# Five gate weight corrections per mixer moved from VectorE to GpSimd

## The edit

GpSimd writes WL of gate units 6, 8, 10, 12 and 14 of both mixers. It takes them in order: for each it waits until the low half before it is counted and until its own high half is there. VectorE skips these five. Before each low half that follows one of them (7, 9, 11, 13, 15) it waits until GpSimd's is counted, which keeps the count in order. GpSimd's queue has these five ahead of its wait for the end of the recurrent branch, its loads of the normalisation rows and its merge additions.

```diff
+POOL_GATES = (6, 8, 10, 12, 14)
...
                 pool.wait_ge(sem("shift_done"), L + 1)
                 nc.gpsimd.memset(G[:, 16:24, :], 0.0).then_inc(sem("grams_cleared"), 1)
+                for j in POOL_GATES:
+                    u = U0[f"mix{L}"] + N_PROJ + j
+                    pool.wait_ge(sem("wl_ready"), split_value(u - 1))
+                    pool.wait_ge(sem("wh_ready"), split_value(u))
+                    nc.gpsimd.tensor_tensor(wlo(u), raw(u), whi(u).bitcast(fp32), ALU.subtract).then_inc(sem("wl_ready"), 1)
                 pool.wait_ge(sem("rwkv_done"), L + 1)
                 rows("mix", L, 0)
...
                     for j in GATES_DONE[BEHIND[slot]] if slot in BEHIND else ():
+                        if j + 2 in POOL_GATES:
+                            continue
+                        if j + 1 in POOL_GATES:
+                            dve.wait_ge(sem("wl_ready"), split_value(gates + j + 1))
                         low(gates + j + 2)
```

## The program it belongs to

```python
def mixer_block(x, w_in, ..., gate_bias, w_branch, w_out):
    ...
    p_swa, p_rwkv, p_fox, p_dsa, p_gate = split_cols(x @ w_in, IN_GROUPS)
    o_swa = swa_branch(*split_cols(p_swa, SWA_SPLITS), sinks)
    o_rwkv = rwkv7_branch(p_rwkv, mu, w0, w_up, a0, a_up, g_up, k_k, k_a, r_k, gn_g, gn_b)
    o_fox = fox_branch(*split_cols(p_fox, FOX_SPLITS), f_bias)
    o_dsa = dsa_branch(*split_cols(p_dsa, DSA_SPLITS))
    gates = jax.nn.sigmoid(p_gate.reshape(B, S, N_BRANCHES, D_MODEL) + gate_bias)
    ...
        merged = merged + gates[:, :, i] * (o @ w)
```

## The kernel as it stood

| | before |
|---|---|
| time of the profiled execution | 2261.72 us |
| span of its profile | 2259.9 us |
| PE busy | 2172.0 us (96%) |
| DVE busy | 1544.7 us (68%) |
| ACT busy | 1245.6 us (55%) |
| POOL (GpSimd) busy | 58.8 us (3%), 61 instructions |
| chain of waits that ended last | PE 82%, DVE 8%, ACT 5%, issue 3% |
| first mixer, 98 to 266 us: PE / DVE / ACT / POOL busy | 160.57 / 116.76 / 81.32 / 1.10 us |

### Its profile

One profiled execution on the slowest core, in us unless ns is written; L12 is line 12 of the kernel. 1 busy time (PEld: TensorE's weight loads), 2 busy tenths in 40 slices (PEclk: granted clock), 3 DMA queues, 4 the chain that ended last, 5 costly groups with the idle time before them and its releaser, 6 DMA issues.

```text
span 2259.9 us, 36722 instructions
## 1 busy us (share of the span) xinstructions
PE 2172.0 (96%) x14655; PEld 1907.9 (84%) x14655; DVE 1544.7 (68%) x2063; ACT 1245.6 (55%) x1792; POOL 58.8 (3%) x61
## 2 busy tenths in 40 slices
PE   8999999999999999999999998989899999999999
PEld 8987888888988888888888886978788889887887
DVE  6658687767658686776778888766577455565774
ACT  5536656556436644554467776556565354465652
POOL 0000030000000030000000000000000000000000
PEclk9999999999999999999999999999999999999999
DMA  8424366675424359667599998524366643444664
GB/s 261 146 73 132 115 200 192 189 259 164 135 76 131 113 186 242 186 187 195 173 306 337 332 333 295 163 97 165 94 186 187 236 149 124 142 150 112 187 190 144
DMA packets 428088, 411.47 MB, mean 182 GB/s; under 512 B 21232, under 2 KB 392176, under 8 KB 426528
## 3 DMA queue, kind: packets, MB, share of 16 engines
q1 hardware_dynamic: 424208, 391.39, 55.8%
q0 software_dynamic: 3728, 17.96, 2.2%
HBM read 404.06 MB, written 5.24 MB: 181 GB/s over the span
## 4 chain that ended last, share of the span: by engine, by line
PE 82%; DVE 8%; ACT 5%; issue 3%; DMA 1%; POOL 0%; SPq 0%; DVEq 0%; ACTq 0%; POOLq 0%
PE bank L1460 15%; PE bank L1059 12%; PE bank L1463 8%; PE bank L863 5%; PE bank L1643 4%; PE bank L1254 4%; PE bank L1566 4%; PE bank L1665 3%; PE bank L866 3%; DVE WL L2672 2%; PE bank L1646 2%; PE bank L1258 2%; ACT WH L1941 2%; PE bank L987 2%; PE bank L1005 1%
## 5 line engine op out<-in xcount | busy, mean ns | idle before, releaser
L2672 DVE TENSOR_TENSOR WL<-RAW,WH 128x2048 fp32r<-128x2048 f32 (+1 forms) x290 | 657.3, 2269 | 340.2 <-ACT WH L1941 336.5
L1941 ACT ACTIVATE WH<-RAW 128x2048 fp32r<-128x2048 f32 (+2 forms) x289 | 545.7, 1889 | 148.6 <-PE bank L1059 102.2
L1460 PE MATMUL bank<-XTB,WH 128*128 128x512 f32 x1312 | 329.8, 393 | 2.2 <-ACT WH L1941 2.2
L1460 PEld LDWEIGHTS bank<-XTB,WH 128*128 128x128 f32 x1312 | 236.8, 189 | 44.7 <-issue 2.3
L1463 PEld LDWEIGHTS bank<-XTB,WL 128*128 128x128 f32 x1248 | 170.3, 190 | 12.2
L1463 PE MATMUL bank<-XTB,WL 128*128 128x256 f32 x1248 | 174.0, 282 | 0.0
L1254 PE MATMUL bank<-XTB,WH 128*128 128x256 f32 x1024 | 142.8, 289 | 3.4 <-ACT WH L1941 2.2
L1254 PEld LDWEIGHTS bank<-XTB,WH 128*128 128x128 f32 x1024 | 129.0, 192 | 10.7 <-issue 3.3
L2285 ACT ACTIVATE WK<-bank 128x256 f32<-128x256 f32 x132 | 43.4, 381 | 149.8 <-PE bank L1463 135.1
L863 PE MATMUL bank<-XTB,WH 128*128 128x256 f32 x896 | 118.9, 286 | 0.0
L863 PEld LDWEIGHTS bank<-XTB,WH 128*128 128x128 f32 x896 | 111.9, 192 | 2.4 <-issue 2.3
(11 more groups left out here) (578 smaller groups left out, 4043.2 us busy)
## 6 DMA issues: line engine op xcount, KB each, us to landing
RAW<-in_exp_w SPq DMA_DIRECT2D x144, 512.0 KB, 5.4
XRAW<-in_exp_w SPq DMA_DIRECT2D x112, 512.0 KB, 5.4
RAW<-in_w_in SPq DMA_DIRECT2D x105, 512.0 KB, 4.7
RAW<-in_ffn_w_gu SPq DMA_DIRECT2D x88, 512.0 KB, 4.9
RAW<-in_ffn_w SPq DMA_DIRECT2D x66, 512.0 KB, 4.5
RAW<-in_ffn_w_down SPq DMA_DIRECT2D x44, 512.0 KB, 4.4
RAW<-in_xa_w_kv SPq DMA_DIRECT2D x32, 512.0 KB, 4.5
RAW<-in_od_w_in SPq DMA_DIRECT2D x24, 512.0 KB, 4.5
```

The costliest lines, as they stand in the source:

```text
L1460: mm(dst[:, :], wh[:, k, e * P:(e + 1) * P], XTB[:, :, k, :], start=(k == 0), stop=False)
L1941: av(whi(u), raw(u), ACT.Copy).then_inc(sem("wh_ready"), 1)
L2672: v.tensor_tensor(wlo(u), raw(u), whi(u).bitcast(fp32), ALU.subtract).then_inc(sem("wl_ready"), 1)
```

## On the chip

The kernel needs nearly the same time, 0.35% more.

The changed kernel takes 2271.16 us (median of 6 runs, 2265.38 to 2273.35), the kernel before 2263.49 us on the same chips; the ratio is 1.0035 with a 95% interval of 1.0025 to 1.0045. So the change made the kernel 0.35% slower, about 8 us. The profiled execution took 2269.75 us, with a span of 2268.0 us.

What follows compares the result with a forecast made beforehand. TensorE was taken to set the pace, busy 160.57 of 168 us. Per mixer -3.4 + 1.1 + 1.4 = -0.9 us, about -2 us for two, less some slowing, gave 2262 us, range 2257 to 2270.

Steps and rivals of the forecast that it cites:

- its 3.4 us of waits for VectorE: First third of each mixer's attention: TensorE waits 3.1 us for normalised scores and 0.3 us for a low half; all go.
- GpSimd needs 4.8 us for a unit: GpSimd's low half of 2048 columns: estimated 4.8 us, bounded above by 5.2 us, from 512-column additions of 1.28 to 1.30 us.
- Units 6 and 14 come 1.1 and 1.4 us late: GpSimd's low halves reach TensorE 1.1 and 1.4 us late per mixer; units 8, 10 and 12 should just fit.
- Some slowing where both engines read SBUF together: VectorE and GpSimd reading SBUF together: an unsized deduction from the gain; one addition took 3.34 us beside VectorE's work.
- The other side: GpSimd needs 7 us or more per unit beside VectorE: +5 us per mixer, 2273 us; slower by over 0.2%: 0.22.

## Afterwards

### Why the prediction was wrong

It forecast 2262 us, no change to speak of, with a range of 2257 to 2270 us and a chance of 0.22 for slower by over 0.2%. The kernel takes 2271.16 us, 0.35% more than the 2263.49 us before.

**The main cause** is one meeting of two instructions per mixer. GpSimd's subtraction of gate unit 8 (the low half of one streamed piece of the weights, 4.53 us, two SBUF inputs) starts 1.2 us before a VectorE operation on two columns whose two inputs are both in SBUF. That operation takes 0.16 us alone and 3.31 us here, ending with GpSimd's to 0.02 us. TensorE stands 3.71 us for the attention scores behind it, then runs at a granted clock of 0.62 in a window of 8 us and loses 2.5 us more: 6.2 us in the first mixer. The second has the same wait of 3.71 us, a clock of 0.79 in such a window behind it, and loses 1.5 us more: 5.2 us. With unit 8 alone on GpSimd the kernel took 2270.72 us against 2261.25 us before, a ratio of 1.0043; with all five units on GpSimd but unit 8 started behind that operation, 2264.4 us (1.0014); with unit 8 in eight short instructions, 2263.7 us (1.0009, not told from 1). Giving unit 8 back to VectorE and leaving the other four on GpSimd did not help: VectorE's timing shifted, unit 10 met another operation with two SBUF inputs (0.43 us alone, 4.55 us there), and the kernel took 2276.1 us.

The Trainium skill, page "SBUF — State Buffer", section "Who interferes with whom", describes this: GpSimd's read port is VectorE's second one, a VectorE instruction with two SBUF inputs contends with a GpSimd instruction that reads SBUF, and whoever issues first keeps the pair for the whole instruction. The trace agrees: 3.31 us and 4.55 us with two SBUF inputs, 0.42 to 0.69 us as ever with one or with PSUM, and at most 0.49 us of hold when GpSimd's instruction is cut in eight.

Point by point:

- *TensorE sets the pace, so only its 3.4 us of waits for VectorE can be won, and all of them go.* Nearly right: three of the four waits, 2.8 us, vanished from the changed kernel. The fourth, 0.57 us, became the wait of 3.71 us, and where unit 8 started later it was there again with 0.57 us, so relief alone would have won 2.8 us.
- *GpSimd needs 4.8 us for a unit, an estimate from four additions of 512 columns less their fixed cost.* Right: 4.53 to 4.74 us in all ten. The page "GPSIMD Engine Reference" of the Trainium skill, section "Elementwise — side-by-side cycle accounting", has 4497 ns for an addition of 2048 columns; the trace agrees.
- *Units 6 and 14 come 1.1 and 1.4 us late, the others fit.* Right: 0.94 and 1.16 us, no other.
- *Some slowing where both engines read SBUF together.* This is the step that failed. I took one addition of GpSimd's that lasted 3.34 us in place of 1.30 us beside VectorE's work as a small tax, gave it no number in the sum, and did not turn it round: VectorE can be held just as well, for as long as GpSimd's instruction lasts. It cost 3.7 us of TensorE's time per mixer and 1.5 to 2.5 us of slow matmuls behind that, and at unit 6 it gave back about 2.2 us of the 2.3 us by which VectorE had been relieved (2.91 us in place of 0.69 us for one multiplication).
- *Left out: the clock.* A wait of TensorE was priced at its own length. Behind each wait of 2.9 us or more for scores in the first mixer the clock fell (0.62 in the changed kernel, 0.67 with unit 8 given back, 0.79 with unit 8 alone on GpSimd, in the window of 8 us there). In the kernel before, with waits up to 1.76 us, and in the two kernels with unit 8 started later or cut in eight, with waits up to 1.41 us, it did not fall right there. The Trainium skill, "TensorE: Matmul & The Clock Gate", section "What's actually happening", has the array at 1.2 GHz when it has been idle and at 2.4 GHz when busy; the trace agrees, with sixteen 256-column matmuls at 3.78 us in place of 2.18 us after a wait of 2.94 us.
- *The other side: GpSimd needs 7 us or more for a unit, and the time is 2273 us.* The time came near it by luck, the reason did not hold: no subtraction took over 4.75 us.

The trace of the kernel before already shows both directions at GpSimd's addition of 3.34 us, the second of the two in the first line here (start us, us):

```profile
301.58 4.58 POOL L771 TENSOR_TENSOR WK<-WK 128x512 f32<-128x512 f32 x2 [4.82 <-DVE WK L3037]
```
```profile
302.26 2.76 DVE L2672 TENSOR_TENSOR WL<-RAW,WH 128x2048 fp32r<-128x2048 f32 x1
304.94 2.62 DVE L3014 TENSOR_TENSOR XTB<-WK,XTB 128x512 fp32r<-128x512 f32 x2
```

All of these have two inputs in SBUF. VectorE's subtraction ends at 305.02, and the addition beside it lasts until 306.16. VectorE's next operation, the first of the two at 304.94, then takes 1.77 us where the same form takes 0.69 us: it ends 0.56 us behind the addition.

The main cause and the rest add up. Over the two mixers: 6.2 and 5.2 us for the held operation with the slow clock behind it, 4.2 us for the late low halves of units 6 and 14, less 6.8 us of old waits, and 3.0 us for two falls of the clock in the first mixer (at 222 and 239 us) that have no wait in front of them. That is 11.8 us, as measured over the two mixers. Behind them the changed kernel was 3.4 us faster in its profiled execution (1464.6 us in place of 1468.0 us for the same instructions), with two falls of the clock fewer there; this brings the spans to 8.1 us apart, near the 7.7 us between the medians.

Why the clock falls without a wait is open. In the mixers these falls begin during or within 2 us behind a group of matmuls that use four rows; but the kernel before runs the same matmuls and has one such fall in its second mixer (0.80 in the window from 736 us) and none in its first. The version with unit 8 started later has one in the first (0.79 in the window from 232 us) and none in the second, and the version in eight pieces, without any long wait, has two in each. They move with small shifts of time, each is worth about 1.5 us, and one profile per kernel does not show whether the change makes them more frequent.

### What to carry to other kernels

Before work with SBUF inputs is moved to GpSimd, list the VectorE operations with two SBUF inputs that run beside it and lie on the way to TensorE; even one on two columns can cost the whole length of GpSimd's instruction. Keep GpSimd's instructions short there, or order their start behind the critical operation: both took most of the loss away, and neither made the kernel faster than before. Price a wait of TensorE with the slow matmuls that follow it, and do not trust that removing the colliding unit removes the collision, since the shifted timing can produce the next.

### What the runs showed that was not expected

A 0.16 us operation can last 3.31 us, and a 0.43 us one 4.55 us, without any wait in the view of waits: VectorE counts as busy all that time (7.69 of 8 us in the window at 184 us), so a held operation is found by its duration against others of its form, not in idle time. Cutting GpSimd's unit in eight cost GpSimd 1.5 us (6.02 us in place of 4.53) and still made the kernel faster than the changed one (ratio 1.0009 against 1.0035). Giving VectorE one of its units back cost more than leaving it on GpSimd (ratio 1.0067 against 1.0035): two other instructions met, and from the turn of the pair behind their meeting to the next context product TensorE needed 10.0 us in place of 5.9 us.
